# Attention logits with bias, scaling and maximum in one VectorE instruction per head

### What is the reference?

```python
l_loc = jnp.einsum('bhqd,bhrkd->bhqrk', qr, kr).astype(jnp.float32) * scale + bias[None]
l_loc = jnp.where(col_mask[:, None, :], l_loc, NEG_INF).reshape(b, h, GRID_W, nloc)
l_ctx = jnp.einsum('bhqd,bhpd->bhqp', qr, ck).astype(jnp.float32) * scale
p = jax.nn.softmax(jnp.concatenate([l_loc, l_ctx], axis=-1), axis=-1).astype(v.dtype)
```

### What was edited?

Local and context scores of a head now lie side by side in PSUM. For each head, one instruction scales the local scores, adds the bias and leaves the maximum; a second scales the context scores and leaves theirs. A reduction over two numbers for each head replaces the one over all logits and the negation. The bias of mixer C is multiplied by 8 where it is masked, since the scale is now applied after the addition. The reciprocal is taken for two columns and broadcast when TensorE reads it. The copy of the second head's transposed probabilities goes from ScalarE to VectorE, behind the reciprocal; the signal that PSUM has been read now comes with the drain behind the logits.

```diff
+        def score(p, x):
+            at = 1024 * p + 512
+            return ps[:, at - x["nl"]:at], ps[:, at:at + PAST]
...
         def probs_pe(pe, l, u):
...
-            if u:
-                pe.wait_ge(S["pt_copied"], l * NU + u)
+            if u % 2:
+                pe.wait_ge(S["pt_even"], l * NPR + u // 2 + 1)
+            elif u:
+                pe.wait_ge(S["pt_odd"], l * NPR + u // 2)
...
         def logits_dve(dve, l, i):
...
-            sc = ps[:, 0:1024].rearrange("p (u c) -> p u c", u=2)[:, :, 0:nl]
...
-                nc.vector.scalar_tensor_tensor(lg[:, :, 0:nl], sc, L ** -0.5, bias, ALU.mult, ALU.add)
...
-                ins = nc.vector.tensor_scalar(lg[:, :, nl:n], ps[:, 1024:2048].rearrange("p (u c) -> p u c", u=2)[:, :, 0:PAST],
-                                              L ** -0.5, None, ALU.mult)
-            ins.then_inc(S["lg_read"], 1)
+            most = scr[:, 3080 + 4 * (i % 2):3084 + 4 * (i % 2)].rearrange("p (u c) -> p u c", u=2)
+            for p in range(2):
+                loc, past = score(p, x)
...
+                    nc.vector.tensor_tensor_reduce(lg[:, p, 0:nl], loc, bias, L ** -0.5, sink if x["kind"] == "B" else NEG,
+                                                   ALU.add, ALU.max, most[:, p, 0:1])
+                    ins = nc.vector.tensor_scalar(lg[:, p, nl:n], past, L ** -0.5, None, ALU.mult, ALU.max,
+                                                  accum_out=most[:, p, 1:2])
...
-            dve.drain()
-            nc.vector.tensor_reduce(att[:, a:a + 2], lg[:, :, 0:w], AX.X, ALU.max)
-            dve.drain()
-            nc.vector.tensor_scalar(att[:, a + 2:a + 4], att[:, a:a + 2], -1.0, None, ALU.mult).then_inc(S["lg_ready"], 1)
+            dve.drain().then_inc(S["lg_read"], 1)
...
+                nc.vector.tensor_reduce(att[:, a + 2:a + 4], most, AX.X, ALU.max, negate=True).then_inc(S["lg_ready"], 1)
+
+        def copy_dve(dve, l, i):
+            n = PAIRS[i]["n"]
+            dve.wait_ge(S["pt_ready"], l * NU + 2 * i + 2)
+            if i >= 2:
+                dve.wait_ge(S["pv_ready"], l * NPR + i - 1)
+            nc.vector.tensor_copy(ptbuf(2 * i + 1)[:, 0:n], ps[:, 4 * 512:4 * 512 + n]).then_inc(S["pt_odd"], 1)
...
-                    nc.vector.reciprocal(att_rec(i - 1),
-                                         att[:, a:a + 2].unsqueeze(2).to_broadcast([P, 2, L])).then_inc(S["r_ready"], 1)
+                    nc.vector.reciprocal(att_rec(i - 1), att[:, a:a + 2]).then_inc(S["r_ready"], 1)
+                    copy_dve(dve, l, i - 1)
...
             for i in range(NPR + 2):
                 exp(2 * i)
-                copy(2 * i - 1)
                 exp(2 * i + 1)
-                copy(2 * i)
+                copy(i)
```

More of the change, by code:

```diff
@@ L173, in build @@
             conv_ready conv_exp gate_exp rope_ready rope_out sc_ready lg_ready p_ready pt_ready
-            pt_copied pv_ready lg_read r_ready rb_ready o_free mixer_a_done mixer_d_done rpb_loaded out_ready out_free f_ready
+            pt_even pt_odd pv_ready lg_read r_ready rb_ready o_free mixer_a_done mixer_d_done rpb_loaded out_ready out_free f_ready
             f_free f_exp hid_ready out_stored states_out new_kv cache_in attn_done gdn_cols gdn_cols_in gdn_cols_ex gdn_mm gdn_el gdn_cp front_ln rope_free decay_scanned gla_exp gla_front gla_pf
@@ L1434, in rpb_mask @@
             part = rpb.rearrange("p h m c -> p (h m) c")[:, 8 * i:8 * i + 8, :]
-            nc.vector.tensor_tensor(part, part, nmask[:, 1, :].unsqueeze(1).to_broadcast([P, 8, L]), ALU.add)
+            nc.vector.scalar_tensor_tensor(part, part, L ** 0.5, nmask[:, 1, :].unsqueeze(1).to_broadcast([P, 8, L]),
+                                           ALU.mult, ALU.add)
         def gdn_all_dve(dve, l):
@@ L1482, in att_rec @@
         def att_rec(i):
-            return scr[:, 3072 + P * (i % 2):3072 + P * (i % 2) + P].rearrange("p (u c) -> p u c", u=2)
+            return scr[:, 3072 + 2 * (i % 2):3074 + 2 * (i % 2)]
         def att_row(i):
             return scr[:, 3328 + P * (i % 2):3328 + P * (i % 2) + P]
+        def score(p, x):
+            at = 1024 * p + 512
+            return ps[:, at - x["nl"]:at], ps[:, at:at + PAST]
         def pv_bank(i):
@@ L1495, in pair_scores_pe @@
             if l == 0 and i in LATE_AT:
-                mod_ring_pe(pe, base_late + MGROUP * (LATE_AT[i] - 2), bank(2)[:, 256:512])
+                mod_ring_pe(pe, base_late + MGROUP * (LATE_AT[i] - 2), bank(1)[:, 256:512])
             at, kv = slice(x["t"] * P, x["t"] * P + P), slice(x["loc"][0] * P, (x["loc"][-1] + 1) * P)
             for p, h in enumerate(HALVES):
-                mm = nc.tensor.matmul(bank(p)[:, 0:x["nl"]], pj[h, x["q"], at], pj[h, x["k"], kv], start=True, stop=True)
+                mm = nc.tensor.matmul(score(p, x)[0], pj[h, x["q"], at], pj[h, x["k"], kv], start=True, stop=True)
             if x["ctx"]:
                 for p, h in enumerate(HALVES):
-                    mm = nc.tensor.matmul(bank(2 + p)[:, 0:PAST], pj[h, x["q"], at], ck[h, x["c"], :], start=True, stop=True)
+                    mm = nc.tensor.matmul(score(p, x)[1], pj[h, x["q"], at], ck[h, x["c"], :], start=True, stop=True)
             mm.then_inc(S["sc_ready"], 1)
@@ L1518, in pv_pe @@
             x = PAIRS[i]
-            pe.wait_ge(S["pt_copied"], l * NU + 2 * i + 2)
+            pe.wait_ge(S["pt_even"], l * NPR + i + 1)
+            pe.wait_ge(S["pt_odd"], l * NPR + i + 1)
             if i >= 2:
@@ L1530, in pv_pe @@
             for p, h in enumerate(HALVES):
-                mm = nc.tensor.matmul(pv_bank(i)[h, 256:256 + P], att_rec(i)[:, p, :], ident[:, :], start=True, stop=True)
+                mm = nc.tensor.matmul(pv_bank(i)[h, 256:256 + P], att_rec(i)[:, p:p + 1].to_broadcast([P, L]), ident[:, :], start=True, stop=True)
             mm.then_inc(S["pv_ready"], 1)
@@ L1564, in logits_dve @@
-            if l == 0 and i in LATE_AT:
-                nc.vector.tensor_copy(mrow(0, LATE_AT[i]), bank(2)[:, 256:512]).then_inc(S["mod_row"], 1)
-            if x["ctx"]:
-                ins = nc.vector.tensor_scalar(lg[:, :, nl:n], ps[:, 1024:2048].rearrange("p (u c) -> p u c", u=2)[:, :, 0:PAST],
-                                              L ** -0.5, None, ALU.mult)
-            ins.then_inc(S["lg_read"], 1)
-            w = n
+            most = scr[:, 3080 + 4 * (i % 2):3084 + 4 * (i % 2)].rearrange("p (u c) -> p u c", u=2)
@@ new lines, in logits_dve @@
+            for p in range(2):
+                loc, past = score(p, x)
+                c = C_SINK + x["heads"][p]
+                sink = par[:, l, c:c + 1]
+                if x["t"] == 0:
+                    ins = nc.vector.tensor_scalar(lg[:, p, 0:nl], loc, L ** -0.5, sink if x["kind"] == "B" else None,
+                                                  ALU.mult, ALU.max, accum_out=att[:, a + p:a + p + 1])
+                else:
+                    if x["kind"] == "B":
+                        m0 = (x["loc"][0] - x["t"] + 1) * P
+                        bias = swamask[:, m0:m0 + nl]
+                    else:
+                        m0, h = 7 - 2 * (x["t"] - 1), x["heads"][p]
+                        bias = rpb[:, h, m0:m0 + 8, :].rearrange("p m c -> p (m c)")
+                    nc.vector.tensor_tensor_reduce(lg[:, p, 0:nl], loc, bias, L ** -0.5, sink if x["kind"] == "B" else NEG,
+                                                   ALU.add, ALU.max, most[:, p, 0:1])
+                    ins = nc.vector.tensor_scalar(lg[:, p, nl:n], past, L ** -0.5, None, ALU.mult, ALU.max,
+                                                  accum_out=most[:, p, 1:2])
@@ L1571, in logits_dve @@
+            if l == 0 and i in LATE_AT:
+                ins = nc.vector.tensor_copy(mrow(0, LATE_AT[i]), bank(1)[:, 256:512])
+                ins.then_inc(S["mod_row"], 1)
             if x["kind"] == "B":
@@ L1573, in logits_dve @@
                 nc.vector.tensor_copy(lg[:, :, n:n + 1], par[:, l, c:c + 3:2].unsqueeze(2))
-                w = n + 1
-            dve.drain()
-            nc.vector.tensor_reduce(att[:, a:a + 2], lg[:, :, 0:w], AX.X, ALU.max)
-            dve.drain()
-            nc.vector.tensor_scalar(att[:, a + 2:a + 4], att[:, a:a + 2], -1.0, None, ALU.mult).then_inc(S["lg_ready"], 1)
+            dve.drain().then_inc(S["lg_read"], 1)
+            if x["t"] == 0:
+                nc.vector.tensor_scalar(att[:, a + 2:a + 4], att[:, a:a + 2], -1.0, None, ALU.mult).then_inc(S["lg_ready"], 1)
+            else:
+                nc.vector.tensor_reduce(att[:, a + 2:a + 4], most, AX.X, ALU.max, negate=True).then_inc(S["lg_ready"], 1)
[5 more added lines that the diff above has]
+            nc.vector.tensor_copy(ptbuf(2 * i + 1)[:, 0:n], ps[:, 4 * 512:4 * 512 + n]).then_inc(S["pt_odd"], 1)
         def attn_dve(dve, l):
@@ L1610, in exp, with copy @@
                                          accum_out=att[:, z:z + 1]).then_inc(S["p_ready"], 1)
[L1612 to L1618, removed]
```

(10 more changed lines are left out.)

### What does the profiler show before the change?

One profiled execution on the slowest core, in us unless ns is written; L12 is line 12 of the kernel. 1 busy time (PEld: TensorE's weight loads), 2 busy tenths in 40 slices (PEclk: granted clock), 3 DMA queues, 4 the chain that ended last, 5 costly groups with the idle time before them and its releaser, 6 DMA issues.

```text
span 2445.5 us, 52023 instructions
## 1 busy us (share of the span) xinstructions
PE 2182.3 (89%) x22734; PEld 1372.9 (56%) x22734; DVE 1592.7 (65%) x2501; ACT 1094.5 (45%) x1400; POOL 84.2 (3%) x94
## 2 busy tenths in 40 slices
PE   2999988777989999998999988887879999999894
PEld 1566678755545555554566678755554454444442
DVE  3656545577355454456746545586469999988796
ACT  3333412346142222213333422365347878877683
POOL 0000000000000000000000000000000111100001
PEclk7999979889989999999999979888869999999897
DMA  8210010052143435121211010010069999998895
GB/s 311 78 56 34 8 39 4 32 226 92 70 172 121 173 146 233 53 87 35 78 53 36 1 46 4 19 55 1 1 278 403 406 406 406 405 403 347 331 372 213
DMA packets 58290, 381.23 MB, mean 156 GB/s; under 512 B 7280, under 2 KB 8432, under 8 KB 16592
## 3 DMA queue, kind: packets, MB, share of 16 engines
q1 hardware_dynamic: 46704, 321.01, 33.4%
q0 software_dynamic: 11360, 56.89, 6.0%
HBM read 362.41 MB, written 15.47 MB: 155 GB/s over the span
## 4 chain that ended last, share of the span: by engine, by line
PE 76%; DVE 13%; ACT 5%; DVEq 2%; DMA 2%; issue 1%; SPq 1%; ACTq 0%; POOL 0%; PEldq 0%
PE ps L147 11%; PE ps L148 11%; PE ps L149 11%; PE ps L1983 7%; PE ps L1957 5%; PE ps L1959 5%; PE ps L1958 5%; PE ps L320 2%; PE ps L1259 2%; PE ps L1255 2%; PE ps L1243 1%; DVE att L1576 1%; PE ps L1512 1%; PE ps L1265 1%; DVE work L260 1%
## 5 line engine op out<-in xcount | busy, mean ns | idle before, releaser
L147 PE MATMUL ps<-scan,work 128*128 128x512 f16 (+1 forms) x1024 | 286.6, 304 | 40.1 <-DVE work L260 32.8
L148 PE MATMUL ps<-scan,work 128*128 128x512 f16 (+1 forms) x1024 | 287.7, 304 | 0.0
L149 PE MATMUL ps<-scan,work 128*128 128x512 f16 (+1 forms) x1024 | 284.3, 303 | 0.0
L1941 DVE SCALAR_TENSOR_TENSOR work<-ring,work 128x2048 f16<-128x2048 f32 x68 | 154.1, 2287 | 21.3 <-ACT work L1937 21.3
L1664 DVE SCALAR_TENSOR_TENSOR xT<-ps,mod,xT 128x128 f32<-128x128 f32 x208 | 102.3, 544 | 96.0 <-PE ps L149 96.0
L147 PEld LDWEIGHTS ps<-scan,work 128*128 128x128 f16 x1024 | 100.8, 98 | 112.3 <-issue 32.2
L147 PE MATMUL ps<-pj,scan 128*128 128x128 f16 (+1 forms) x544 | 152.2, 304 | 10.4 <-DVE pj L495 7.4
L1941 DVE SCALAR_TENSOR_TENSOR scan<-ring,scan 128x2048 f16<-128x2048 f32 x68 | 155.5, 2288 | 8.4 <-ACT scan L1937 8.4
L1941 DVE SCALAR_TENSOR_TENSOR pj<-hT,pj 128x2048 f16<-128x2048 f32 x68 | 152.5, 2284 | 6.3 <-ACT pj L1937 6.3
L148 PE MATMUL ps<-pj,scan 128*128 128x128 f16 (+1 forms) x544 | 154.9, 304 | 0.0
L260 DVE SCALAR_TENSOR_TENSOR work<-ring,work 128x2048 f16<-128x2048 f32 x52 | 118.5, 2288 | 55.8 <-ACT work L253 55.3
(11 more groups left out here) (416 smaller groups left out, 5081.4 us busy)
## 6 DMA issues: line engine op xcount, KB each, us to landing
ring<-in_e SPq DMA_DIRECT2D x136, 1024.0 KB, 8.4
hT<-in_e SPq DMA_DIRECT2D x68, 1024.0 KB, 8.0
ring<-in_d SPq DMA_DIRECT2D x33, 1024.0 KB, 6.5
ring<-in_wmod SPq DMA_DIRECT2D x24, 1024.0 KB, 9.3
ring<-in_win SPq DMA_DIRECT2D x24, 1024.0 KB, 4.9
pj<-in_wmod POOLq DMA_DIRECT2D x12, 1024.0 KB, 7.0
hT<-in_wmod POOLq DMA_DIRECT2D x12, 1024.0 KB, 15.9
yslots<-pj POOLq DMA_DIRECT2D x17, 512.0 KB, 8.6
```

The lines of the kernel that those rows point to most:

```text
L147: nc.tensor.matmul(out, w[0], x[0], start=start, stop=False)
L148: nc.tensor.matmul(out, w[0], x[1], start=False, stop=False)
L149: return nc.tensor.matmul(out, w[1], x[0], start=False, stop=stop)
L1941: nc.vector.scalar_tensor_tensor(msplit(n)[1], mring(n), W_SCALE, msplit(n)[0], ALU.mult, ALU.subtract).then_inc(S["m_used"], 1)
```

### How long did it take before?

| | us |
|---|---|
| measured time, median of 3 (2445.56 to 2452.78) | 2448.91 |
| span of the profiled execution | 2445.5 |
| TensorE busy (matmul) over the span | 2182.3 |
| VectorE busy | 1592.7 |
| ScalarE busy | 1094.5 |
| layer 0, stretch 496 to 602: TensorE, VectorE, ScalarE busy | 93.93, 79.65, 59.91 |
| layer 1, stretch 1597 to 1640: the same | 38.37, 38.32, 26.20 |
| layer 1, stretch 1640 to 1660: the same | 19.33, 19.27, 15.04 |

### Did it help?

The kernel now needs 0.74% more time.

| | before | after |
|---|---|---|
| median (4 runs each), us | 2448.2 | 2465.23 |
| lowest to highest, us | 2445.56 to 2452.78 | 2464.56 to 2472.66 |
| span of the profiled execution, us | 2445.5 | 2470.9 |
| VectorE busy over the span, us | 1592.7 | 1548.3 |
| ScalarE busy over the span, us | 1094.5 | 1071.3 |

The ratio is 1.0074, with a 95% interval of 1.0061 to 1.0087: about 18 us slower (0.0074 × 2448; the medians are 17.0 us apart), although VectorE is busy 44 us less and ScalarE 23 us less. The two attention stages are 7.8 and 9.8 us longer, 17.6 us together. The profiled execution after took 2472.66 us, 7.4 us above the median of its kernel; the rest of its longer span, 25.4 − 17.6 = 7.8 us, lies outside attention. There the change touches only the instruction that masks the bias, and that took 0.68 us before and after, so nothing in the traces ties these 7.8 us to the change.

A forecast was written before the change was run, and what follows sets the result against it. The prediction took a VectorE-TensorE wait loop to bound attention: about 5.6 us against 4.84 per C pair, some 0.7 us more for each of 16 latent pairs, about 10 us a layer, giving 2469 us, range 2455 to 2484.

The forecast's parts named there:

- VectorE set the pace before: Middle of attention, kernel before: VectorE works through a mixer C pair's 4.84 us without pause, TensorE close behind.
- VectorE's own sum after the change: Attention, one mixer C pair: VectorE's own work falls to about 3.9 us.
- The order closes a loop: Attention pairs: next scores await drained logits, second transposes follow scores, copy awaits transposes, next logits follow copy; about 5.6 us.
- The loop's size: Mixer C pair: logits 2.1, drain and handovers 0.25, scores 1.49, transposes 0.75, copy 0.8, product 0.2; about 5.6 against 4.84 us.
- some 0.7: Attention: some 0.7 us more for each of a layer's 16 latent pairs, less in small context pairs.
- About 10 us a layer: Attention of each layer: about 10 us longer, with next to nothing lost where layer 0 waits for weights.
- A few us upward for running maxima: Attention logits on VectorE: four running maxima may cost more than plain passes; a few us allowed upward.
- TensorE's order hides the copy: Attention: VectorE's shorter sum counts and TensorE alone bounds the pairs, about 2442 us; chance of a faster end 0.11.
- TensorE's clock: Layer 1 attention: a lower TensorE clock, not tied to the copy, explains the loss; stays near 2465 us; no chance given.

### Why was the prediction right?

The change made the kernel slower, 2465.23 us against 2448.2 (ratio 1.0074, 1.0061 to 1.0087), and the main cause is one placement: VectorE copies the second head's transposed probabilities, and that copy waits for transposes which come late on TensorE, and holds up the next logits behind it on VectorE. With both copies on ScalarE, and all else of the change kept, the kernel took 2446.49 us; with VectorE copying the first head instead, the same work on every engine, 2448.36 us. Neither can be told from the kernel before (ratios 0.9995 and 0.9994, each known to about 0.1%). With the old logits and the separate maximum, but with that copy on VectorE, it took 2461.6 us: the copy alone brings 13.0 of the 17.0 us. The rest is not certain by the times; in the traces the fused logits let the next scores start 0.21 us later in a C pair. The forecast was 2469 us, in a range of 2455 to 2484.

Point by point:

- **VectorE set the pace before.** Right: over four latent pairs of layer 1 (C, C, B, B) it was busy 17.80 of 18.43 us. But what counted is that TensorE stood just behind, with 17.86 us for the same four pairs when nothing else held it up. VectorE's relief could gain 0.57 us in four such pairs. With both copies on ScalarE the two attention stages were 7.9 us shorter in the profiled execution, but the kernel's time showed no gain beyond its interval. VectorE's own sum after the change, forecast as about 3.9 us for a C pair, was 3.32 (5.31 less 1.99 idle), since neighbouring instructions overlap; the time did not hang on it.
- **The order closes a loop.** Right. Scores of the next pair wait for the logits to be drained, the second transposes stand behind these scores on TensorE, the copy waits for the transposes, and the next logits stand behind the copy on VectorE. For a C pair after the change, start to start: logits and drain 2.08 us, scores 1.49, transposes and handover 0.80, copy 0.74 (it lasts 0.82 and overlaps the product), output product 0.20, together 5.31 us; before it was 4.84. VectorE idled 1.99 us in each such pair, in front of the copy.
- **The loop's size.** The sum of 5.6 us for a C pair was 0.3 too long: 0.25 for the drain and handovers had been counted on top of logits that measured 2.08 with them. Mixer B pairs, which had not been summed, lost more: 5.26 and 5.25 us after, where they had taken 4.37, since their shorter bias and maximum (0.94 and 1.49 us against 1.21 and 1.75) had made them faster before. The four pairs lost 0.47, 0.49, 0.89 and 0.88 us, on average 0.68, against a forecast of some 0.7. So the average came out by luck, by two errors in opposite directions.
- **About 10 us a layer.** Layer 1 grew by 9.8, layer 0 by 7.8 us. In layer 0 a transfer of modulation weights held the chain for 11.02 us before and is not in the chain after, so by the chain part of the loss fell into a wait that was there anyway, as forecast; no run tested this by itself.
- **A few us upward for running maxima.** Not needed. Reading a maximum out takes 0.08 us, and the next instruction starts at the same moment (both at 1657.79).
- **The other way it might have ended, that TensorE's order hides the copy (2442 us).** It does hide the first head's copy and not the second's. With the first head's copy on VectorE the gain forecast for that case did not appear: the ratio was 0.9994, with 0.9983 as the lower bound, where 2442 us would be 0.9972.

A rule of the Trainium skill would have pointed the other way. Its page "Perfetto Trace Analysis", under "Identifying the Most-Contended Engine", says to optimise the engine with the highest occupancy first, TensorE being judged by its weight loads and not by its matmuls. By that VectorE came first, with 17.80 of 18.43 us in the four pairs against 13.00 us of weight loads. This case bears it out only in part: with both copies on ScalarE 7.69 us less of VectorE made the four pairs 0.57 us shorter, while in the change 4.87 us less made them 2.73 us longer, because the order of the waits changed with it. The page "PSUM — Partial Sum Buffer", under "Engine vs sequencer instructions", says that VectorE works through its queue strictly in order and that matmuls start in program order. The traces agree: in a C pair after the change, the next pair's scores ended at 1660.82, by when the transposes behind them had begun (1660.75), yet its logits started only at 1662.49, right behind the copy (1661.55) and the output product (1662.29).

TensorE's clock was the strongest other candidate for layer 1. In the profiled execution the stretch from the first scores to the seventh latent pair's logits grew from 36.67 us at a mean granted clock of 0.81 to 44.60 us at 0.73, and two C pairs in it, at 0.74, were 6.62 us apart (1634.71 to 1641.33). Taking six times 0.68 us for the loop and 0.52 us more of the context pairs off these 7.93 us leaves about 3.3 us. It is not the main cause: the four latent pairs of layer 1 lost 2.73 us at full clock before and after, layer 0 lost 7.8 us although more than half of it (from 545 us to its end at 611) ran at full clock, and with VectorE copying the first head the same stretch took 38.73 us at the same mean clock of 0.73, 5.87 us less than in the kernel after. What made the clock lower in these single executions than in the one before stays open.

### What carries over to other kernels?

Before moving work to an engine that has room, or making room on a busy one, write down for each instruction what it waits for and what waits behind it in the same queue: here a copy of 0.82 to 0.96 us behind the late transposes made a pair 0.82 us longer on average than the same copy behind the early ones (21.16 against 17.89 us for four pairs), where it cost nothing. Two engines that hand a buffer back and forth are fast only as long as each has other work to do while the other uses it; here work removed from that gap (the 1.75 us maximum) gained nothing, and work added at its end (the copy) was paid in full. And look at how far the next engine stands behind the one that sets the pace (17.86 against 18.43 us here) before hoping for what a large cut in busy time might bring.

### What did the runs show of the hardware?

- A fused multiply, add and maximum over 512 columns from PSUM took 0.68 us on VectorE, as long as scaling and bias alone over 512 columns in the kernel before (0.68). Its maximum was read out by an instruction of 0.08 us that overlapped the next one. A scaling of 256 columns took 0.42 us with the maximum and without. So in these shapes the maximum added nothing but its read-out; the separate pass over 1536 columns had cost 1.75 us.
- A reciprocal took 0.95 us over 128 columns and 0.17 us over two, while a product over 128 columns took 0.23 us.
